# Experts to retention in a fused two-block model: first query tile evacuated before the last norm's squares, and high parts multiplied first in the closing tiles

### Which function is being tuned?

```python
x = first_block(...)      # ends: x_lat = x_lat + g2 * ff_lat; return rms_norm(x_lat, final_g)
for i in range(4):        # second_block
    h = rms_norm_2(x, norm_mix[i])
    m = retention_mixer(h, ...) if i % 3 == 0 else ...
    x = x + m
    x = x + squared_relu_mlp(rms_norm_2(x, norm_ffn[i]), ffn_w1[i], ffn_w2[i])
...
def retention_mixer(xn, w_in, q_gain, k_gain, gn_w, gn_b, w_out):
    proj = xn @ w_in                        # 1024 -> 6144
    q, k, v, g = jnp.split(proj, [D_MODEL, 2 * D_MODEL, 4 * D_MODEL], axis=-1)
    q = rms_norm_2(q.reshape(b, s, RET_HEADS, RET_DK), q_gain)
    k = rms_norm_2(k.reshape(b, s, RET_HEADS, RET_DK), k_gain)
    q = apply_rotary(q, s)
    k = apply_rotary(k, s) * (RET_DK ** -0.5)
    ...
```

### What was edited?

In the first query tile of both retentions, the three passes are put in another order: for each block, the high activations are multiplied with both weight parts after waiting for the high part alone, and then the low activations after waiting for the low part. In `("ret", 0)` ScalarE first evacuates the first query tile (gain and squares), and then casts the next weight tile, takes the squares of the final norm's output and makes the retention's norm factor. Three buffers change places, since the gained queries are now written while the row of `final_g` is still in use.

```diff
--- before.py
+++ after.py
@@ -396,8 +396,8 @@
 
         E2, WQK = SM[:, 220:222], SM[:, 224:240].rearrange("p (h i) -> p h i", i=2)
         EQ, RK = SM[:, 240:248].rearrange("p (h i) -> p h i", i=2), SM[:, 248:256].rearrange("p (h i) -> p h i", i=2)
-        m1, m2 = two(ar(11008, 512)), two(ar(11520, 512))
-        QG = [two(ar(12032, 512)), two(ar(13056, 512))]
+        m1, m2 = two(ar(12032, 512)), two(ar(11520, 512))
+        QG = [two(ar(11008, 512)), two(ar(13056, 512))]
         PP = SQ2[0][:, 0:384]
         SGT = ar(12544, 1024).rearrange("p (t n) -> p t n", t=4)
         YN = [ar(13568 + 512 * s, 512) for s in range(2)]
@@ -605,10 +605,25 @@
                 a = acts or H8
                 bs = [banks.next(pe, group, "b", use, m) for m in range(n // 256)]
                 i, w = take()
-                for k in range(8):
+                if ready in CLOSE:
+                    for q in range(4):
+                        if q == 1:
+                            turned(ready, 1)
+                        pe.wait_ge(*ahi.at("n", ready, q))
+                        for k in (2 * q, 2 * q + 1):
+                            for m in range(2):
+                                ps, c = bank[bs[0]][:, 256 * m:256 * m + 256], slice(128 * m, 128 * m + 128)
+                                ah = a[0][:, k, 0:n]
+                                pe.matmul(ps, w[0][:, k, c], ah, start=k == 0 and m == 0, stop=False, skip_group_check=True)
+                                pe.matmul(ps, w[1][:, k, c], ah, start=False, stop=False, skip_group_check=True)
+                        pe.wait_ge(*vlo.at("n", ready, q))
+                        for k in (2 * q, 2 * q + 1):
+                            for m in range(2):
+                                ps, c = bank[bs[0]][:, 256 * m:256 * m + 256], slice(128 * m, 128 * m + 128)
+                                x = pe.matmul(ps, w[0][:, k, c], a[1][:, k, 0:n], start=False, stop=k == 7,
+                                              skip_group_check=True)
+                for k in range(0 if ready not in CLOSE else 8, 8):
                     if ready is not None and k % 2 == 0:
-                        if k == 2 and ready in CLOSE:
-                            turned(ready, 1)
                         pe.wait_ge(*low_ready(ready, k // 2))
                     for m in range(2):
                         ps = bank[bs[m]][:, 0:512] if n == 512 else bank[bs[0]][:, 256 * m:256 * m + 256]
@@ -1654,7 +1669,8 @@
                 outputs(4, 1)
                 seam("moe")
                 rstd("first")
-                take()
+
+            def squares_of_first():
                 for h in range(2):
                     for i in range(2):
                         ac.wait_ge(*xr.at("x", "first", 2 * i + h))
@@ -1687,7 +1703,7 @@
                 for h8 in range(8):
                     if i or h8:
                         take()
-                    if h8 == 0:
+                    if i and h8 == 0:
                         rstd(st)
                     gain = ("ret_q_norm_2", "ret_k_norm_2")[h8 // 4]
                     b = banks.of("b", (st, "qk", h8), 0)
@@ -1701,6 +1717,10 @@
                         ac.wait_ge(*mm.at("squares", i, h8 - 2))
                     ac.activation(SQ2[h8 % 2], bank[b][:, :], ACT.Square).then_inc(*aps("square", st, h8))
                     banks.free(("b", (st, "qk", h8), 0), aps)
+                    if i == 0 and h8 == 0:
+                        take()
+                        squares_of_first()
+                        rstd(st)
                 for c in range(2):
                     take(4)
                     if c == 0:
```

### What did one profiled run look like?

The page is one execution under the profiler, slowest core; times in us unless marked ns, Lnnn a source line. Parts: engine busy times, 40 slices in busy tenths (PEclk is TensorE's granted clock), DMA queues, the critical chain, the costliest instruction groups (busy, mean ns, idle before and its releaser), DMA issues.

```text
span 2015.0 us, 26351 instructions
## 1 busy us (share of the span) xinstructions
PE 1953.8 (97%) x10828; PEld 1649.5 (82%) x10828; DVE 1322.0 (66%) x1682; ACT 1056.4 (52%) x1337; POOL 7.3 (0%) x8
## 2 busy tenths in 40 slices
PE   9899989999999999999999999999999999999998
PEld 4788877778889888888887888897788898888886
DVE  3877665688875566665795665656665675567654
ACT  4337664577754456444564544455544454555443
POOL 0000000000000000000000000000000000000000
PEclk9999999999989999999998999999999999999999
DMA  9851216699955444655421555451356555346561
GB/s 346 294 173 59 84 43 227 235 324 312 308 183 166 149 145 163 203 183 196 139 84 63 188 175 202 154 185 64 128 188 207 173 189 183 126 147 207 171 207 73
DMA packets 230563, 354.86 MB, mean 176 GB/s; under 512 B 7690, under 2 KB 180523, under 8 KB 230188
## 3 DMA queue, kind: packets, MB, share of 16 engines
q1 hardware_dynamic: 229714, 352.90, 52.0%
q10 hardware_dynamic: 730, 0.27, 0.1%
HBM read 352.10 MB, written 1.05 MB: 175 GB/s over the span
## 4 chain that ended last, share of the span: by engine, by line
PE 87%; DVE 6%; ACT 4%; issue 1%; DMA 1%; POOL 0%; SPq 0%; DVEq 0%; ACTq 0%
PE bank L599 14%; PE bank L601 13%; PE bank L600 13%; PE bank L639 11%; PE bank L618 6%; PE bank L619 6%; PE bank L620 6%; PE bank L637 5%; PE bank L1212 2%; DVE wlo L1905 1%; ACT whi L1359 1%; PE bank L962 1%; DMA raw<-in_hg_w_in 1%; PE bank L642 1%; PE bank L730 1%
## 5 line engine op out<-in xcount | busy, mean ns | idle before, releaser
L1905 DVE TENSOR_TENSOR wlo<-raw,whi 128x2048 fp32r<-128x2048 f32 x282 | 644.3, 2290 | 219.2 <-ACT whi L1359 217.9
L1359 ACT CAST whi<-raw 128x2048 fp32r<-128x2048 f32 x282 | 536.1, 1907 | 156.5 <-PE bank L601 119.0
L639 PE MATMUL bank<-HH,whi 128*128 128x512 f32 x1024 | 365.7, 397 | 0.5
L599 PE MATMUL bank<-whi,YH 128*128 128x512 f32 x816 | 321.5, 394 | 6.4 <-DVE YL L2486 2.5
L618 PE MATMUL bank<-HH,whi 128*128 128x256 f32 (+1 forms) x1024 | 314.9, 307 | 10.8 <-ACT ARENA L1498 4.0
L600 PE MATMUL bank<-wlo,YH 128*128 128x512 f32 x816 | 319.4, 391 | 0.0
L601 PE MATMUL bank<-whi,YL 128*128 128x512 f32 x816 | 319.4, 391 | 0.0
L620 PE MATMUL bank<-HH,wlo 128*128 128x256 f32 (+1 forms) x1024 | 306.9, 300 | 0.0
L619 PE MATMUL bank<-HL,whi 128*128 128x256 f32 (+1 forms) x1024 | 306.9, 300 | 0.0
L637 PE MATMUL bank<-HH,wlo 128*128 128x256 f32 x896 | 252.2, 282 | 0.0
L639 PEld LDWEIGHTS bank<-HH,whi 128*128 128x128 f32 x1024 | 192.2, 188 | 44.5 <-issue 1.5
(11 more groups left out here) (383 smaller groups left out, 2180.6 us busy)
## 6 DMA issues: line engine op xcount, KB each, us to landing
raw<-in_ffn_w SPq DMA_DIRECT2D x128, 1024.0 KB, 5.3
raw<-in_ret_w_in SPq DMA_DIRECT2D x48, 1024.0 KB, 5.2
ARENA<-in_w_mod SPq DMA_DIRECT2D x21, 1024.0 KB, 9.9
raw<-in_hg_w_in SPq DMA_DIRECT2D x20, 1024.0 KB, 7.4
raw<-in_ret_w_out SPq DMA_DIRECT2D x16, 1024.0 KB, 4.9
raw<-in_moe_w_gate SPq DMA_DIRECT2D x26, 512.0 KB, 5.0
raw<-in_moe_w_up SPq DMA_DIRECT2D x26, 512.0 KB, 6.0
raw<-in_moe_w_down SPq DMA_DIRECT2D x12, 1024.0 KB, 7.2
```

The source lines that it names most:

```text
L599: pe.matmul(ps, lh, rh, start=start, stop=False)
L639: x = pe.matmul(bank[bs[m]][:, :], w[0][:, k, c], HW[:, k, :], start=k == 0, stop=k == 7, skip_group_check=True)
L1359: ac.copy(whi[i % NS][:, :], raw[place[i]][:, :]).then_inc(*whi_("w", i))
L1905: ve.tensor_tensor(wlo[i % NS][:, :], raw[place[i]][:, :], f32(whi[i % NS][:, :]), SUB).then_inc(*wlv("w", i))
```

### How fast was the old version?

| what | before |
|---|---|
| median of 3 runs | 2016.06 us (2015.94 to 2017.7) |
| the profiled execution's own time, and its span | 2016.28 us, 2015.0 us |
| mean granted TensorE clock | 0.989 |
| PE busy | 1953.8 us (97%) |
| DVE busy | 1322.0 us (66%) |
| ACT busy | 1056.4 us (52%) |
| weight DMA, mean | 176 GB/s |
| chain that ended last, PE's share | 87% |
| PE waiting for HL at the seam into ("ret", 1) | 0.2 us, once |

### Did it help?

The edit hardly moved the run time (-0.2%).

| | before | after |
|---|---|---|
| median of 10 runs | 2017.06 us (2015.94 to 2021.75) | 2012.14 us (2009.64 to 2016.95) |
| ratio, 95% interval | | 0.998 (0.9971 to 0.9988) |
| the profiled execution's own time | 2016.28 us | 2016.95 us |

A forecast was written before the change was run, and what follows sets the result against it. TensorE was taken to bound the kernel (97% busy), so only its idle time and clock around the two seams count. Gains of 1.0 + 0.1 + 0.2 + 1.1 + 1.5 + 0.5 = 4.4 us gave 2011.7 us, range 2009.8 to 2013.8.

The forecast's parts named there:

- faster by over 0.2%: Outcome for the whole kernel: a time below 2012.0 us, chance 0.56.
- within 0.2%: Outcome for the whole kernel: a time within 0.2% of before, chance 0.40.
- the term for the first seam: Experts into first retention: high parts first starts TensorE earlier, minus 1.0 us; the third block's gap adds 0.1.
- the second seam: Seam into the second retention: TensorE's gap is only 0.2 us, so minus 0.1 to 0.2 us.
- the wait: First retention: TensorE's 1.12 us wait for ScalarE's squares of the first query tile vanishes, minus 1.1 us.
- The clock term: After the wait for the squares: the clock stays up instead of 0.54, minus 1.5 us.
- The first gap: First seam: TensorE's 1.14 us idle before the first low part shrinks with high parts first, minus 1.0 us.
- its clock term: After the first gap: the clock, low at 0.57, may recover earlier, worth 0 to 1.5 us, counted 0.5.
- The gap before the third block: First seam: TensorE's 0.14 us gap at the third block goes too, counted 0.1 us.
- What moved later: Norm squares, weight cast and first head's rotation come up to 1.4 us later relative to TensorE; nothing waits.
- Carried to the end: After the seams: no later TensorE wait was for a DMA or weight, so the shift should reach the end.

### Why was the prediction right, and where its terms were off?

The forecast was 2011.7 us, faster by 4.4 us, range 2009.8 to 2013.8. Measured were 2012.14 us and a ratio of 0.998 (0.9971 to 0.9988), on the border between the two outcomes that were given most of the chance, "faster by over 0.2%" (0.56) and "within 0.2%" (0.40). Two stretches of TensorE hold the gain in the traces. The first runs from the first transposes after the experts to the broadcast of the norm factor in the first retention: 26.70 us before, 23.29 us after, 3.41 us less. The second is the same in the second retention: 21.85 and 21.25 us, 0.60 us less. Together they give 4.0 us. That the total came so close is partly luck: the term for the first seam was about 1.0 us too high, the terms for the second seam and for the wait together about 0.5 us too low.

**The main cause: one wait of 1.1 us, and the half clock that followed it.** Before, ScalarE first cast a weight tile, took the four squares of the final norm and made the norm factor (for which it waited 0.68 us itself). Only then did it evacuate the first query tile, at 585.39 us, though TensorE had completed that tile at about 580.0 us (start, us, engine, line, operation, tiles [idle before]):

```profile
579.55 1.89 ACT L1359 CAST whi<-raw 128x2048 fp32r<-128x2048 f32 x1
579.69 0.28 PE L620 MATMUL bank<-HH,wlo 128*128 128x256 f32 x1
...
583.78 0.63 ACT L1369 ACTIVATE ARENA<-X 128x512 f32<-128x512 f32 x1
...
585.19 0.30 ACT L1377 ACTIVATE SM<-SM 128x2 f32<-128x2 f32 x1 [0.68 <-DVE SM L1928]
```

TensorE waited 1.12 us for that tile's squares. With only the evacuation moved ahead, the first stretch fell from 26.70 to 24.03 us, and the whole kernel took 2013.7 us against 2017.11 us. The forecast gave this 1.1 + 1.5 = 2.6 us; 2.67 us were measured. Counted from start to start, the 3.41 us of the whole change are 0.57 us from the earlier products, 1.28 us from the wait (the first matmul behind a wait also comes later), and 1.56 us from the clock: from the squares' sums to the broadcast it is 8.20 us before and 6.64 us after.

**The clock term, right in size.** After that wait the granted clock was 0.54, which is the lower of the two levels, 1.2 GHz, in nearly all of the stretch, and 17 matmuls ran in 3 us where 27 run at 2.4 GHz. With the old order and ten unread matmuls filling the wait, the squares still came no earlier, but the clock stayed at 1.00, 26 matmuls ran in 3 us, and the first stretch fell by 1.44 us. In these traces a wait of 1.1 us cost 2.6 us. At the lower level the 256-column matmuls start 0.21 us apart (589.32 and 589.53 us in the kernel before), at the upper 0.12 us (585.33 and 585.45 us). The Trainium skill, "TensorE: Matmul & The Clock Gate", section "Back-to-back issue gap", gives N / 1.2 ns for an isolated matmul of N columns at the lower level, by estimate 213 ns for 256, and this trace agrees. For the upper level its N / 2.4 + 2.5 ns gives by estimate 109 ns; the trace has 120 ns with a weight load for each matmul, and the measurement decides. The same page's section "A second HAM failure mode: psum-queue depth-cycling" tells of frequent short idle times between groups of matmuls that bring the clock down. Here one idle time was enough, and the run with the filled wait agrees that the idle time was what mattered. Its section "HAM oscillation — how this bites in real kernels" has as its rule that the clock suffers from idle times longer than this one; in this trace one of 1.12 us was enough, and the measurement decides.

**What the forecast did not say: such a wait doesn't always bring the half clock.** It was counted as certain. In both traces that have this wait, those of the kernel before and of the one with the order of the products alone, the half clock followed. But a wait of 1.09 us for VectorE, in a later layer and the same in every kernel, was followed by none of it in two traces of five. The first row is from the kernel before, the second from the run with the evacuation alone (stretch, length; PE, PEld, DVE, ACT, POOL busy; clock, DMA share, GB/s):

```profile
1357.00:1362.00 5.00, 4.26 (x34) 3.92 (x34) 3.38 (x10) 3.27 (x5) 0.00 (x0) 1.00 0.09 34
1353.00:1358.00 5.00, 4.57 (x23) 3.91 (x24) 3.12 (x9) 3.10 (x4) 0.00 (x0) 0.66 0.03 13
```

A wait of 1.14 us at 45 us brought none in any of the five (the clock was 1.00 from 43 to 58 us in all). So 2.6 us is what the wait cost in the traced executions; in how many of the others the clock fell isn't known. The medians fit a frequent fall: 2013.7 us without the wait, 2015.49 us with the wait filled, 2017.11 us before.

**The first gap: over-estimated, and its clock term had no ground.** The forecast was 1.1 us from high parts first at the first seam, and 0.5 us more for a clock that might recover sooner, read from the low clock behind the gap ahead of the first product. The first product did start 0.91 us earlier (2.17 instead of 3.08 us after the first transposes). But the clock had fallen before that gap, in the 2.17 us of waiting for X ahead of the transposes, and the transposes themselves already ran at 0.50. Without the gap it rose no sooner: 6.7 us of the seam ran at 0.50 in both kernels, and the clock rose 6.3 us after the first transposes before, 6.6 us with the whole change, and 6.8 and 6.5 us in two runs with the old order of products. The work that had been pulled forward was done at half speed: 0.91 us is about four of these products, which at full clock take 0.5 us. The second transposes took 1.88 us instead of 1.30 us, and the lead shrank to 0.42 us where the products resume. The gap before the third block went too, worth 0.24 us where 0.14 had been read. With this half of the change alone the first stretch was 0.65 us shorter, and the whole kernel took 2015.61 us against 2017.11 us. So 1.6 us forecast, about 0.65 measured. That step failed: the start of the work was taken for its end, and the hope for an earlier recovery rested on a gap that had not brought the half clock.

**The second seam: under-estimated.** Forecast 0.1 to 0.2 us from the one gap of 0.2 us that the profile's list of waits names; measured 0.60 us, and 0.56 us with the order of the products alone. The list names only the gap before the third block, at 1618.48 us, which cost 0.25 us from start to start. The first product too had waited, most likely for the low part, which was written by 1614.39 us. The profile names no releaser there, but at the first seam the product also started 0.14 us behind the low part:

```profile
1613.52 0.87 DVE L2011 SCALAR_TENSOR_TENSOR HL<-bank,PRM,HH 128x256 fp32r<-128x256 f32 x2 [0.56 <-ACT HH L1403]
1614.04 0.40 PE L601 MATMUL bank<-whi,YL 128*128 128x512 f32 x1
1614.54 0.36 PE L618 MATMUL bank<-HH,whi 128*128 128x256 f32 x1
1616.04 1.04 PE L699 MATMUL bank<-CST,X 128*128 128x128 f32 x8
...
1618.22 0.28 PE L620 MATMUL bank<-HH,wlo 128*128 128x256 f32 x1
1618.48 0.39 PE L618 MATMUL bank<-HH,whi 128*128 128x256 f32 x1
```

After, with the high part enough to begin:

```profile
1615.15 0.39 PE L601 MATMUL bank<-whi,YL 128*128 128x512 f32 x1
1615.37 0.28 PE L617 MATMUL bank<-HH,whi 128*128 128x256 f32 x1
...
1616.81 1.03 PE L714 MATMUL bank<-CST,X 128*128 128x128 f32 x8
```

The first product follows 0.22 us behind the one before it instead of 0.50 us, and the second transposes come 0.35 us earlier (3.68 instead of 4.03 us after the first). 0.35 + 0.25 are the 0.60 us. The clock was 1.00 there, so nothing of the lead was lost.

**What moved later cost nothing.** The forecast had the norm's squares and the cast up to 1.4 us later relative to TensorE, with about 9 us to spare. From the start of the norm factor to its broadcast it was 9.86 us before (585.19 to 595.05 us) and 5.78 us after (587.60 to 593.38 us). So the slack shrank by 4.1 us, more than was said, but enough was left: no wait of TensorE stands between the squares and the broadcast, and 27 matmuls run in 3 us there.

**Carried to the end, as far as the times can tell.** The ratio's interval, 2.4 to 5.8 us, holds the 4.0 us of the two stretches. In the profiled executions the part between the seams took 2.8 us more after than before. After has half-clock stretches at 969 and 1368 us that before had not, and before has one at 1021 us that after had not; all lie at waits that both kernels have. The kernel before with the filled wait, which has neither part of the change, had half-clock stretches at 974 and 1359 us as well. Whether the change shifts their frequency isn't settled; the ten-run medians, 4.9 us apart, give no sign that it costs anything.

### What carries over to other kernels?

Price a short wait of a busy TensorE with the clock that may fall behind it: here 1.1 us of waiting cost 2.6 us in the traces, and ten unread matmuls in the wait got the second part back without touching the first. Treat that second part as a chance and not as a certainty, and look in several traces. When an engine has two jobs ready, give it first the one that TensorE asks for next, even if the other began earlier. Before a low clock is blamed on a gap, look whether it was low already ahead of it. An earlier start inside a half-clock stretch is worth less than its lead: 0.91 us of lead became 0.42 us.

### What did the runs show of the hardware?

The ten times of after spread over 7 us with identical instructions, and they follow the mean granted clock: 2009.64 to 2011.88 us at 0.991 or 0.992, 2012.41 to 2014.07 us at 0.989, 2016.95 us at 0.987. One single profiled execution can thus hide a 4 us gain. The same wait of TensorE can be followed by a half clock in one execution and not in another: one of 2.90 us, in a layer that no kernel changed, was followed by full clock before (972.27 to 977.00 us at 1.00) and by half clock with the evacuation alone (970.80 to 974.80 us at 0.57). The stretches between two instructions near the change repeat far better: from the first transposes to the broadcast in the second retention, 21.85, 21.86 and 21.84 us in the three kernels with the old order of products.
